# Lag matrices stored in whole rows of 96 partitions, and a block sum moved between two convolution taps

## The edit

A set's lag matrices are stored with eight transfers of 96 partitions, one for each window of lags, where 24 transfers of 16 partitions were. They take along the 16 rows of each group that do not count, into a DRAM tensor laid out as (set, window, 96 rows, half, 128). A load now picks the 16 rows that count: eight transfers of 16 partitions x 3 x 256 elements a set, one for each window, where one transfer of 128 partitions was. The order of the groups inside the room changes with it. In turns 1 to 19 of the up projection `second_sum` is issued between the two taps of the gate instead of after them.

```diff
--- before.py
+++ after.py
@@ -3153,10 +3153,8 @@
         sp.wait_ge(self.taken, 2 * b + 2)
         each = CT // self.PARTS
         for j in range(each * part, each * (part + 1)):
-            for i in range(MB):
-                sp.dma_start(self.g.dram["toeplitz"][b // 2, j * SH:(j + 1) * SH, (b % 2) * MB + i, :],
-                             self.taps[b % 2][self.STEP * i:self.STEP * i + SH, CT - 1 - j:2 * CT - 1 - j, :].rearrange("p e h -> p (e h)")
-                             ).then_inc(self.stored[b % 2], 16)
+            sp.dma_start(self.g.dram["toeplitz"][b // 2, j, :, b % 2, :], self.taps[b % 2][:, CT - 1 - j:2 * CT - 1 - j, :].rearrange("p e h -> p (e h)")
+                         ).then_inc(self.stored[b % 2], 16)
 
     def left(self):
         return 6 * self.N - self.begun
@@ -3204,7 +3202,7 @@
         sp.wait_ge(self.cp_stored, 16 * self.N)
         sp.wait_ge(self.bt_stored, 16 * self.N)
         for s in range(2):
-            sp.wait_ge(self.stored[s], self.stored_before[s] + 16 * CT * MB * (self.N // 2))
+            sp.wait_ge(self.stored[s], self.stored_before[s] + 16 * CT * (self.N // 2))
 
     def make_skip(self, pool):
         for i in range(MB):
@@ -3274,7 +3272,7 @@
         kt = [self.tap_view(ps, d) for d in range(2)]
         dve.wait_ge(self.tapped, b + 1)
         if b >= 2:
-            dve.wait_ge(self.stored[b % 2], self.stored_before[b % 2] + 16 * CT * MB * (b // 2))
+            dve.wait_ge(self.stored[b % 2], self.stored_before[b % 2] + 16 * CT * (b // 2))
         elif b == 0:
             dve.wait_ge(self.skipped, MB)
         v.tensor_copy(self.taps[b % 2][:, CT:2 * CT - 1, :].rearrange("p e h -> p (e h)"), kt[0][:, SH:P])
@@ -4003,11 +4001,13 @@
 
         @block.vector
         def _(dve):
-            def taps(j, which):
+            def taps(j, which, between=None):
                 t, source = (t_val, pairs.value(j)) if which else (t_gate, pairs.gate(j))
                 col, at = j + which * KF, 4 * j + (0 if which else 2)
                 dve.wait_ge(centred, 2 * j + (1 if which else 2))
                 nc.vector.scalar_tensor_tensor(t[:, 1:L], source[:, 0:L - 1], tap(0, col), t[:, 1:L], ALU.mult, ALU.add).then_inc(tapped, 1)
+                if between is not None:
+                    between()
                 dve.wait_ge(tapped, at + 1)
                 nc.vector.scalar_tensor_tensor(t[:, 0:L - 1], source[:, 1:L], tap(2, col), t[:, 0:L - 1], ALU.mult, ALU.add).then_inc(tapped, 1)
 
@@ -4071,8 +4071,7 @@
                 else:
                     pairs.second_block(dve, q - 1)
                     taps(j - 1, 1)
-                    taps(j - 1, 0)
-                    pairs.second_sum(dve, q)
+                    taps(j - 1, 0, lambda: pairs.second_sum(dve, q))
                     merge(j - 1)
                     pairs.dve_low(dve, q, 6)
                     ada_steps(q, (0,))
@@ -4350,11 +4349,11 @@
     yf = [free_hi[:, r, :] for r in (2, 6)]
 
     cp_room = [free_lo[:, 2 + 2 * s:4 + 2 * s, 0:GB * P] for s in range(2)] + [low[:, 0:2 * GB * P // LC, :]]
-    tap_room = [free_lo[:, 6 + s, 0:GB * P].unsqueeze(1) for s in range(2)] + [u_f[:, 0:GB * P // LC, :]]
+    tap_room = [free_lo[:, 6 + s, 0:GB * P].rearrange("p (r t) -> p r t", t=LC) for s in range(2)] + [u_f[:, 0:GB * P // LC, :]]
     ROOMS = len(cp_room)
     states = [free_hi[:, 4 * s:4 * s + 2, 0:GB * NLAT].rearrange("p c (i n) -> p c i n", n=NLAT) for s in range(2)]
     y = [free_hi[:, 3 + 4 * s, 0:GB * NLAT].rearrange("p (i n) -> p i n", n=NLAT) for s in range(2)]
-    LOADS = 32
+    LOADS = 16 * (1 + CT)
     width = S5W
 
     def cp_of(s, c, i):
@@ -4363,8 +4362,7 @@
         return cp_room[s][:, at // n, at % n:at % n + P]
 
     def taps_of(s, i):
-        n = tap_room[s].shape[-1]
-        return tap_room[s][:, i * P // n, i * P % n:i * P % n + P]
+        return tap_room[s][:, i % MB, i // MB * P:i // MB * P + P]
 
     def tok(t):
         return free_hi[:, t // 2, (t % 2) * BANK:(t % 2 + 1) * BANK].rearrange("p (c i n) -> p c i n", c=2, n=P)
@@ -4458,11 +4456,13 @@
             put(KD - 1, 1)
 
             def load(b):
+
                 s = b % ROOMS
                 sp.dma_start(cp_room[s], g.dram["cp"][b].rearrange("p c i n -> p (c i n)").rearrange("p (r t) -> p r t", t=cp_room[s].shape[-1])
                              ).then_inc(loaded[s], 16)
-                sp.dma_start(tap_room[s], g.dram["toeplitz"][b].rearrange("p i n -> p (i n)").rearrange("p (r t) -> p r t", t=tap_room[s].shape[-1])
-                             ).then_inc(loaded[s], 16)
+                for j in range(CT):
+                    rows = g.dram["toeplitz"][b, j].rearrange("(i s) r n -> s i (r n)", i=MB)
+                    sp.dma_start(tap_room[s][j * SH:(j + 1) * SH, :, :], rows[0:SH, :, :]).then_inc(loaded[s], 16)
 
             load(0)
             load(1)
@@ -4911,7 +4911,7 @@
             return evacuate
 
         image_stored = semaphore("bias_image_stored")
-        g.dram["toeplitz"] = nc.dram_tensor("scratch_toeplitz", (GROUPS // GB, P, GB, P), F32).ap()
+        g.dram["toeplitz"] = nc.dram_tensor("scratch_toeplitz", (GROUPS // GB, CT, StepMatrices.ROWS, GB // MB, P), F32).ap()
         g.dram["fz_lo"] = nc.dram_tensor("scratch_fz_lo", (KD, P, D), F32).ap()
         g.dram["spill"] = nc.dram_tensor("scratch_spill", (3 * HEADS, P, L), F32).ap()
         cond = tile(whole, "cond", [P, KD, 32])
```

## What the kernel has to compute

```python
# first block, feed-forward part (D = 1024, L = 1024 tokens, D_FF = 2816)
h2 = modulate(rms_norm(x, ffn_norm_w[i]), sh_f, sc_f)
u = depthwise_conv3(h2 @ w_up[i], conv_w[i], conv_b[i])
gate, val = jnp.split(u, 2, axis=-1)
x = x + g_f[:, None, :] * ((jax.nn.silu(gate) * val) @ w_down[i])

def depthwise_conv3(u, w, bias):
    up = jnp.pad(u, ((0, 0), (1, 1), (0, 0)))
    return w[0] * up[:, :-2] + w[1] * up[:, 1:-1] + w[2] * up[:, 2:] + bias

# second block, even layer: a bidirectional linear recurrence (S5) in 48 groups
# of 16 channels with 64 complex states, one call for each direction
def s5_direction(u, lam_re, lam_im, log_step, b_re, b_im, c_re, c_im):
    lam = lax.complex(lam_re, lam_im)
    step = jnp.exp(log_step)[:, None]
    lam_bar = jnp.exp(lam * step)
    b_bar = ((lam_bar - 1.0) / lam)[..., None] * lax.complex(b_re, b_im)
    bu = lax.complex(jnp.einsum('btgh,gph->btgp', u, b_bar.real),
                     jnp.einsum('btgh,gph->btgp', u, b_bar.imag))
    a = jnp.broadcast_to(lam_bar, bu.shape)
    _, s = lax.associative_scan(_linear_recurrence, (a, bu), axis=1)
    return (jnp.einsum('btgp,ghp->btgh', s.real, c_re)
            - jnp.einsum('btgp,ghp->btgh', s.imag, c_im))
# y = forward + flipped backward + d * u, then gelu, a sigmoid gate, an output projection
```

## Baseline

| | before |
|---|---|
| time, median of 3 | 2324.01 us (2321.83 to 2325.11) |
| the profiled execution | 2321.3 us, span 2319.5 us |
| TensorE busy (matmul) | 2156.7 us, 93% |
| VectorE busy | 1560.8 us, 67% |
| ScalarE, GpSimd busy | 813.6 us, 906.3 us |
| DMA moved | 334.63 MB, mean 144 GB/s |
| stores of lag matrices | 384 of 8 KB, median 1.8 us from issue to landing |
| loads of lag matrices | 8 of 384 KB, median 7.7 us |

### One profiled run, no edit

How to read it: one execution, slowest core, us unless ns; L and a number is a source line. 1 busy time by engine, 2 the same in 40 slices (tenths; PEclk the granted TensorE clock), 3 DMA queues, 4 the chain that set the end, 5 groups by cost and what they waited for, 6 DMA issues and landing times. The chain is left out here.

```text
span 2319.5 us, 29443 instructions
## 1 busy us (share of the span) xinstructions
PE 2156.7 (93%) x11196; PEld 1740.3 (75%) x11196; DVE 1560.8 (67%) x2275; ACT 813.6 (35%) x1117; POOL 906.3 (39%) x696
## 2 busy tenths in 40 slices
PE   5999998799999999999898899899998899999998
PEld 3887787588777787888676677588877777777876
DVE  4775506798768888887576666687996645874343
ACT  4104422578334344333322222305223333433331
POOL 0221331531244878887544343211000011688720
PEclk8999998899999999999999999899999899999999
DMA  6595722332322333332565564296346533111132
GB/s 265 198 312 174 205 73 110 109 119 83 147 96 95 117 126 124 110 120 99 202 216 192 181 195 155 98 318 200 118 150 227 191 127 111 40 55 55 55 118 82
DMA packets 144009, 334.63 MB, mean 144 GB/s; under 512 B 17207, under 2 KB 79319, under 8 KB 139737
## 3 DMA queue, kind: packets, MB, share of 16 engines
q1 hardware_dynamic: 140868, 327.61, 41.4%
q10 hardware_dynamic: 3000, 5.15, 0.6%
HBM read 259.52 MB, written 89.95 MB: 151 GB/s over the span
## 5 line engine op out<-in xcount | busy, mean ns | idle before, releaser
L282 POOL TENSOR_TENSOR w_lo<-w_staged,w_hi 128x1024 fp32r<-128x1024 f32 x26 | 64.1, 2467 | 381.4 <-ACT w_hi L232 381.2
L2181 POOL TENSOR_TENSOR w_lo<-w_staged,w_hi 128x1024 fp32r<-128x1024 f32 x31 | 78.8, 2541 | 260.1 <-ACT w_hi L2165 260.1
L3522 POOL TENSOR_TENSOR w_lo<-w_staged,w_hi 128x512 fp32r<-128x512 f32 x61 | 86.6, 1421 | 72.4 <-ACT w_hi L3518 72.4
L232 ACT CAST w_hi<-w_staged 128x1024 fp32r<-128x1024 f32 (+1 forms) x33 | 33.8, 1024 | 212.9 <-DMA w_staged<-in_w_u 38.8
L3226 POOL TENSOR_TENSOR ff_room<-s_par 128x480 f32<-128x480 f32 x32 | 37.7, 1178 | 156.7 <-DMA scratch_cp<-ff_room 149.4
L2189 PE MATMUL ps_in<-h_hi,w_hi 128*128 128x512 f32 x272 | 87.6, 403 | 7.1 <-DVE h_lo L1454 5.2
L2165 ACT CAST w_hi<-w_staged 128x1024 fp32r<-128x1024 f32 x31 | 32.5, 1049 | 164.0 <-PE ps_in L2189 115.7
L2189 PE MATMUL ps_in<-h_lo,w_hi 128*128 128x512 f32 x272 | 86.2, 398 | 0.0
L2189 PE MATMUL ps_in<-h_hi,w_lo 128*128 128x512 f32 x272 | 85.7, 396 | 0.0
L3001 DVE CUSTOM_DVE_ANT_0 att_s<-ps_s,att_bias 128x1024 f32<-128x1024 f32 x64 | 75.8, 1222 | 14.7 <-PE ps_s L2904 10.4
L3518 ACT CAST w_hi<-ff_room 128x512 fp32r<-128x512 f32 x60 | 36.8, 613 | 137.3 <-POOL ff_room L3539 128.3
(11 more groups left out here) (776 smaller groups left out, 6941.1 us busy)
## 6 DMA issues: line engine op xcount, KB each, us to landing
w_staged<-in_w_ff SPq DMA_DIRECT2D x46, 512.0 KB, 3.6
x_in<-in_w_ada SPq DMA_DIRECT2D x16, 1024.0 KB, 8.1
scratch_bias<-scratch_line SPq DMA_DIRECT2D x32, 512.0 KB, 7.7
att_bias<-scratch_bias SPq DMA_DIRECT2D x32, 512.0 KB, 3.3
ada_w<-in_w_ada SPq DMA_DIRECT2D x8, 2048.0 KB, 13.1
scratch_x<-x SPq DMA_DIRECT2D x3, 4096.0 KB, 13.3
scratch_ff_a<-mixed SPq DMA_DIRECT2D x22, 512.0 KB, 3.5
ff_raw<-scratch_ff_a SPq DMA_DIRECT2D x20, 512.0 KB, 5.3
```

The costliest lines, as they stand in the source:

```text
L282: nc.gpsimd.tensor_tensor(st.lo[i % 2][:, 0:widths[i]], st.staged[i % 2][:, 0:widths[i]], st.hi[i % 2][:, 0:widths[i]].bitcast(F32), ALU.s ...
L2181: nc.gpsimd.tensor_tensor(st.lo[i % 2][:, :], st.staged[i % 2][:, :], st.hi[i % 2][:, :].bitcast(F32), ALU.subtract).then_inc(st.split, 1)
L3522: self.nc.gpsimd.tensor_tensor(self.slot(self.st.lo, q, m), self.weights[m], self.slot(self.st.hi, q, m).bitcast(F32), ALU.subtract).then_ ...
```

## Measured

Run time went down by 1.2%.

The changed kernel takes 2294.85 us (median, 2292.24 to 2299.03) beside 2324.21 us for the kernel before: a ratio of 0.9882, 95% interval 0.9867 to 0.9897, about 29 us less. The profiled executions differ by 2319.5 - 2295.0 = 24.5 us, and the traces say where. The marks are starts of instructions: the first turn's first value tap and the last turn's first gate tap on VectorE, the last low x high product of the down projection, the first and last state product of the S5 output stage.

A forecast was written before the change was run, and what follows sets the result against it. The prediction took TensorE to bound both feed-forward stages, so only its waits could be won: -11 (stores) - 1.5 (sum moved) + 4 (loads) = -8.5 us, giving 2315.5 us, range 2307 to 2325.

The forecast's parts named there:

- The sum between the taps: Up projection: the moved sum ends one tap, 1.3 us, earlier; at most 3.2 us of TensorE's waits return, counted as 1.5 us.
- The counter-effect named in the prediction: Up projection: the second tap, Silu and the merge move 0.7 us later, giving some of the moved sum's gain away.
- The stores: Down projection: 8 issues of 24 free 8.7 us of SyncE's queue a set; 11 of 16.3 us of waits return.
- The loads: S5 output stage: eight load issues a set make SyncE's queue slower than the sets; 4 us lost over the last five.

## Review

### Why the prediction was wrong in size

The prediction was right that the kernel gets faster and named the three places, but gave 2315.5 us with a range of 2307 to 2325 us, and the change took the kernel from 2324.21 to 2294.85 us. **The main cause of the measured outcome is two waits of TensorE that the change shortens or takes away: the wait for output and input matrices held up in SyncE's full queue (the down projection became 16.1 us shorter), and the wait for a sum on VectorE in 14 turns of the up projection (10.7 us); narrow loads later give 5.2 us back.** With the sum moved alone the kernel took 2311.0 us beside 2323.5; with the transfers changed alone, 2303.0 us.

**The sum between the taps: counted 1.5 us, worth 10.7 us. This step failed.** The prediction took TensorE's listed waits for the sum, 3.2 us in all, as the most that could come back. Two things were wrong with that. The same wait also stood in the list under GpSimd's low parts, 3.6 + 1.6 = 5.2 us: by the profile those ended last, yet with the sum moved alone they were gone as well, and in the changed kernel the product starts before the low part ends. And the list counts a wait only from the modelled end of the last product: in one turn the idle time shown was 0.53 us, but the starts of the two products lay 0.92 us apart where 0.23 is the pace, a loss of 0.69 us. Together they come to the size measured: 14 waits of 3.2 + 5.2 = 8.4 us, and 0.16 us more for each by that one turn, make an estimate of 10.6 us. The turn times show it without any releaser. A turn without additional work took 19.86 us before and 19.10 us after; 14 of the 21 intervals between one pair of taps and the next got 0.72 to 0.93 us shorter, 11.0 us in sum, and of the other seven the longest, those of 21.0 to 21.5 us, got no shorter. In one of them, which began at 855.83 us before, the sum ended at 861.53 and the fourth product started at 863.14, so it was not waiting for the sum. The counter-effect named in the prediction, a later Silu and merge, cost nothing visible: in the turn compared the merge waited 1.10 us for Silu where it had waited 0.50, and the turn became 0.79 us shorter all the same.

**The stores: counted 11 us, worth 16.1 us. The mechanism was right; this term of the sum was too small.** Eight issues of a set's lag matrices in place of 24 take 4.13 us of the queue where 13.03 were taken, 8.9 us a set, as forecast (8.7). With the 24 issues put back, the bytes and layout as changed, the down projection took 300.1 us, against 283.4 with eight and 299.5 before. What was too small is the share of TensorE's idle time that hung on the queue. The prediction held it to the two largest waits, 16.3 us, and took two thirds of them. The load waits alone fell by 7.9 us and those for GpSimd by 4.8. Of the last 3.4 of the 16.1 us, 1.9 us are TensorE's busy time in the stage, 270.6 us before and 268.8 after, at a granted clock of 0.97 and 0.98; 1.5 us were not traced to a wait of their own. GpSimd waited 149.4 us for its own stores to land before and 117.0 us after, which is how a shorter queue reached it. SyncE itself shows the turn-over: it waited 18 us for GpSimd's matrices and VectorE's low parts in this stage before, 93 us after. Before, the queue had little idle time of its own and was late for what stood behind the lag stores. Perfetto Trace Analysis, a page of the Trainium skill, says under DMA Instruction — HWDGE (DVE, Sync) that the profiled window of an issue ends when the sequencer is free for its next instruction. The trace agrees: the windows last 0.42 us (median), and in a row of 24, 13.03 us in all, one begins every 0.54 us. DMA: Bandwidth & Descriptors of the Trainium skill says, under Issuing engines are not separate DMA queues, that the sequencer's time to initiate a DMA is "usually small relative to the DMA itself". For one store of 8 KB the issue took 0.54 us beside 1.8 us to landing; but 24 in a row kept the queue for 13.03 us, and there the issues and not the landings set the pace, so the measurement decides.

**The loads: counted 4 us lost, 5.2 us measured in the trace, 3 to 5 us over the four kernels that have them. This step held.** Nine issues a set make the queue slower than TensorE: sets came 4.85 to 5.08 us apart where they had come 4.02. With only the loads cut, the stage took 36.9 us where it had taken 31.8, and TensorE waited 2.9 + 1.5 = 4.4 us for lag matrices in it where it had waited 0.2; the time of the whole kernel (2324.7 beside 2323.5 us) did not settle the price by itself.

What stays open: the medians are 29.4 us apart and the two profiled executions 24.5 us, of which the three stages named make 21.6 us. 3.8 us lie ahead of all changed code, within what unchanged code varies by. The two parts measured alone give 12.5 + 20.5 = 33 us, more than the 29 of both; runs of one kernel spread by up to 8.5 us, so whether a few us are really shared between the parts was not told apart.

### What to carry to other kernels

Read a repeated stage by its period and by the distances between the starts of products before reading the list of waits: here the list showed 3.2 us for a wait that was worth 11, because the idle time shown began only at the modelled end of the last product, and because another engine, which finished 0.06 us later, got the name. Price an issuing queue by issues times their duration against the time of the turn that it serves, and look at how long the queue itself waits; if it hardly waits, fewer and wider transfers can be worth more than part of the waits listed behind it: here 16.1 us where 11 were counted, with twice the bytes. Check the reader's side too: cutting one wide load into eight put a price of the same kind, 3 to 5 us, on another stage.

### What the runs showed that was not expected

The issue of a lag store cost the same at either height: the median was 0.420 us for 16 partitions (8 KB) and 0.428 us for 96 (48 KB), and the median landing went from 1.8 to 2.8 us. So the 3.1 MB more that were written (HBM writes 89.95 MB before, 93.09 MB after) cost nothing that a trace shows, beside 256 store issues fewer.

Pace between neighbouring products, not busy time, was the measure of TensorE here: the windows of 80 us in the up projection before show 78.2 us of it busy, and yet most turns could be made some 0.76 us, 4%, shorter.
